# Recurrent remainders, wider ScalarE operations, first loads and filler products in a two-block network

### What does this kernel compute?

```python
def first_block(x, ...):          # two layers
    x = x + attn_conv_mixer(rms_norm(x, norm_mix[0]))    # window attention beside a gated convolution
    x = x + swiglu(rms_norm(x, norm_ffn[0]))             # hidden width 3584
    x = x + recurrent_mixer(rms_norm(x, norm_mix[1]))    # see below
    x = x + moe_swiglu(rms_norm(x, norm_ffn[1]))         # 8 experts, 2 for each token
    ...
def recurrent_mixer(h, ...):
    y, x = split(h @ w_in);  y = gelu(y)
    xc = causal_depthwise_conv(x, conv_w) + conv_b
    r, i = sigmoid(xc @ ga_w + ga_b), sigmoid(xc @ gx_w + gx_b)   # per head of 128
    a = exp(-8 * r * softplus(-lam));  b = sqrt(1 - a * a) * (i * xc)
    hs = scan(h[t] = a[t] * h[t-1] + b[t])
    return (y * hs) @ w_out
def second_block(x, ...):         # two layers: three kinds of attention or gating, merged, then swiglu
    ...
    return rmsnorm(x, final_norm)
```

### What was edited?

Five things change. The remainders of channels 0 to 2 stand earlier in VectorE's order (`RL`). ScalarE's Relu takes two channels at once, Sqrt four, and the Gelu of channels 0 to 3 is one operation. At the start the first norm weights come as a 128 x 1024 array, already repeated for each partition, right behind the first input tile and ahead of one weight piece; the rest waits for the input tile, and TensorE runs ten products of zeros. Between the two halves of the experts' choice TensorE runs five products whose result nobody reads, and the counts go ahead of the gather. Some forty numbers in `skip` change, in the norms, the experts and the second block.

```diff
+        ZERO = at("ZERO", [128, 256], F32, base + 57344)
...
+        rq, rsq, rgl = signal("rq", range(4)), signal("rsq", range(2)), signal("rgl", [0])
...
+        def RL(m):
+            return 73 + 2 * m if m < 3 else RO(m) + 2
...
             e.dma_start(X[:, 0, :], A["x"][tile(0), :]).then_inc(x_in[0], 16)
+            e.dma_start(G[:, 0, :], A["gain0"]).then_inc(gain_in[0], 16)
+            pieces_to(1)
             e.dma_start(CST[:, 0:128], A["cst"][:, 0:128]).then_inc(id_in, 16)
-            gains(0)
+            e.wait_ge(x_in[0], 16)
             pieces_to(3)
...
             def hy():
+
+                e.wait_ge(*zero.of(0))
+                for _ in range(10):
+                    e.matmul(B[4][:, 0:256], lhsT=ZERO[:, 0:128], rhs=ZERO[:, :], start=True, stop=True)
                 e.wait_ge(id_in, 16)
...
             def m_sums(t):
                 emptied(2 + t, p1.of(t))
-                e.wait_ge(*mk.of(t))
                 if t:
                     e.matmul(B[3][:, 0:8], lhsT=cst(C_ONES, 128), rhs=MK[:, 0:8], start=True, stop=False)
+
+                    for h in range(5):
+                        e.matmul(B[0][:, :], lhsT=XNH[:, 0, 0:128], rhs=XNH[:, 0, 0:512], start=True, stop=True)
+                e.wait_ge(*mk.of(t))
...
                 m_sums(1)
-                for q in range(2):
-                    for _ in m_quarter(0, q):
-                        pass
                 emptied(6, cnt.of(0))
...
                 r.then_inc(*cnt_mm.by(0))
+                for q in range(2):
+                    for _ in m_quarter(0, q):
+                        pass
...
-                yield from skip(RO(m) + 2 - RN(m))
+                yield from skip(RL(m) - RN(m))
                 e.wait_ge(*rhi.of(m))
                 e.tensor_tensor(rOLO[:, m, :], rY[:, m, :], R(rOHI[:, m, :]), ALU.subtract).then_inc(*rlo.by(m))
...
-                e.wait_ge(*rth.of(m))
-                e.activation(rM[:, m, :], rM[:, m, :], ACT.Relu, scale=-1.0).then_inc(*rq.by(m))
+                if m % 2:
+                    e.wait_ge(*rth.of(m))
+                    e.activation(rM[:, m - 1:m + 1, :], rM[:, m - 1:m + 1, :], ACT.Relu, scale=-1.0).then_inc(*rq.by(m // 2))
                 yield from skip(RS(m) - RC(m) - 8)
-                e.wait_ge(*rq.of(m))
-                e.activation(rM[:, m, :], rM[:, m, :], ACT.Sqrt).then_inc(*rsq.by(m))
+                if m % 4 == 3:
+                    e.wait_ge(*rq.of(m // 2))
+                    e.activation(rM[:, m - 3:m + 1, :], rM[:, m - 3:m + 1, :], ACT.Sqrt).then_inc(*rsq.by(m // 4))
...
-                    e.wait_ge(*ryv.of(m))
-                    e.activation(rY[:, m, :], rY[:, m, :], ACT.Gelu_apprx_tanh).then_inc(*rgl.by(m))
+                    if m == 3:
+                        e.wait_ge(*ryv.of(3))
+                        e.activation(rY[:, 0:4, :], rY[:, 0:4, :], ACT.Gelu_apprx_tanh).then_inc(*rgl.by(0))
...
             def m_hidden(x, cb):
-                yield from skip(7)
+                yield from skip(8)
...
             def k_job(l, t):
                 yield from skip(73 + 7 * t)
-                yield from skip(4)
+                yield from skip(3)
```

More of the change, by code:

```diff
@@ L526, in gain @@
             return gain_in[s % 2], 16 * (s // 2 + 1)
-        mhalf = signal("mhalf", [0])
+        mhalf, zero = signal("mhalf", [0]), signal("zero", [0])
         sq, ms, rs = (signal(k, norms, T) for k in ("sq", "ms", "rs"))
@@ L552, in program @@
         rxb = signal("rxb", range(4, 8))
[L553 to L556, removed]
+        rc0, rth, ri, rp, rex, ryv, rp2, rhi, rlo = (
+            signal(k, CH) for k in ("rc0", "rth", "ri", "rp", "rex", "ryv", "rp2", "rhi", "rlo"))
+        rq, rsq, rgl = signal("rq", range(4)), signal("rsq", range(2)), signal("rgl", [0])
+        rgm, rc, rsc = signal("rgm", CH, on=hqt), signal("rc", CH, on=hkd), signal("rsc", CH, on=hmx)
         rsig = signal("rsig", CH, H, on=hvc)
@@ L762, in DS @@
         def DS(u):
-            return (212, 218, 222, 226, 231, 240, 245, 249)[u]
+            return (214, 218, 222, 226, 231, 240, 245, 249)[u]
         def sync(e):
@@ L884, in gated @@
                 yield from skip(RS(m) + 6 - RC(m) - 17)
-                e.wait_ge(*rsq.of(m))
+                e.wait_ge(*rsq.of(m // 4))
                 e.wait_ge(*ri.of(m))
@@ L888, in gated @@
                 yield from skip(RO(m) - RS(m) - 7)
-                e.wait_ge(*(rgl if m < 4 else ryv).of(m))
+                e.wait_ge(*(rgl.of(0) if m < 4 else ryv.of(m)))
                 e.wait_ge(*rsc.of(m))
@@ L1156, in m_slots_later @@
             def m_slots_later(x):
-                yield from skip(25)
+                yield from skip(20)
                 m_slots(x)
             def m_hidden(x, cb):
-                yield from skip(7)
+                yield from skip(8)
                 e.wait_ge(*mhm.of(x, cb))
@@ L1166, in m_combine @@
             def m_combine(x, h):
-                yield from skip(18)
+                yield from skip(16)
                 for t, b in ((0, 7), (1, 5 + h)):
@@ L1175, in m_combine @@
                              stop=True).then_inc(*mcm.by(x, h, t))
-                    yield from skip(2)
+                    yield from skip(1)
             def m_second():
@@ L1244, in experts @@
                 r.then_inc(*cnt_mm.by(0))
+                for q in range(2):
+                    for _ in m_quarter(0, q):
+                        pass
                 def first_slots():
-                    yield from skip(5)
+                    yield from skip(6)
                     m_slots(0)
@@ L1321, in c_job @@
             def c_job(l, t):
-                yield from skip(85 + 3 * t)
+                yield from skip(86 + 3 * t)
                 e.wait_ge(*cmr.of(l, t))
@@ L1327, in b_job @@
             def b_job(l, k, t):
-                yield from skip((109, 131)[k] + 12 * t)
+                yield from skip((108, 131)[k] + 12 * t)
                 yield from skip(8)
@@ L1363, in cmp_job @@
                     r.then_inc(*pcs_.by(l, t))
-                    yield from skip(6)
+                    yield from skip((6, 6)[t])
                     e.wait_ge(*pcz.of(l, t))
@@ L1433, in x_job @@
             def x_job(l, c, t):
-                yield from skip(6)
+                yield from skip(7)
                 e.wait_ge(*gm.of(l, 2, c, t))
@@ L1549, in norm_job @@
             def norm_job(s, t):
-                yield from skip(1)
+                yield from skip(2)
                 scale(s, t)
                 spread(s, t)
-                yield from skip(3)
+                yield from skip(2)
                 split(s, t, 0)
@@ L1566, in half_job @@
                     if t == 0:
-                        yield from skip(9)
+                        yield from skip(7)
                         rest_of(t, h)
@@ L1572, in half_job @@
                 if h:
-                    yield from skip(11)
+                    yield from skip(7)
                     scale(s, t)
@@ L1649, in hy @@
             def hy():
+                e.memset(ZERO[:, :], 0.0).then_inc(*zero.by(0))
                 e.memset(MHALF, -0.5).then_inc(*mhalf.by(0))
@@ L1841, in m_onehots @@
             def m_onehots(x):
-                yield from skip(64)
+                yield from skip(86)
                 for k in range(2):
@@ L1853, in m_gather @@
             def m_gather(x):
-                yield from skip(16)
+                yield from skip(21)
                 for q in range(4):
@@ L1860, in m_weight_later @@
             def m_weight_later(x):
-                yield from skip(28)
+                yield from skip(39)
                 m_weight(x)
@@ L1876, in m_combine @@
             def m_combine(x, h):
-                yield from skip(10)
+                yield from skip(8)
                 e.wait_ge(*my.of(x, h))
@@ L1880, in m_combine @@
                                        ALU.subtract).then_inc(*myl.by(x, h))
-                yield from skip(14)
+                yield from skip(6)
                 for t, b in ((0, 7), (1, 5 + h)):
@@ L1990, in g_job @@
             def g_job(l):
-                yield from skip(42)
+                yield from skip(40)
                 e.wait_ge(*gsq.of(l))
@@ L2005, in g_job @@
                     r.then_inc(*goc.by(l, t))
-                    yield from skip(2)
+                    yield from skip(0)
                     e.wait_ge(*ghi_.of(l, t))
@@ L2052, in k_job @@
                                 ALU.add).then_inc(*krp.by(l, t))
-                yield from skip(5)
+                yield from skip(4)
                 e.wait_ge(*khi.of(l, t))
@@ L2060, in c_job @@
             def c_job(l):
-                yield from skip(77)
+                yield from skip(78)
                 e.memset(CM[:, 0:384], 0.0).then_inc(*cz.by(l))
@@ L2110, in cmp_job @@
                     e.tensor_tensor(p3, p3, b8(mx), ALU.subtract).then_inc(*pcx.by(l, t))
-                    yield from skip(3)
```

(20 more changed lines are left out.)

### What did one profiled run look like?

How to read it: one execution, slowest core, us unless ns; L and a number is a source line. 1 busy time by engine, 2 the same in 40 slices (tenths; PEclk the granted TensorE clock), 3 DMA queues, 4 the chain that set the end, 5 groups by cost and what they waited for, 6 DMA issues and landing times.

```text
span 2370.6 us, 30651 instructions
## 1 busy us (share of the span) xinstructions
PE 2321.0 (98%) x11318; PEld 1918.4 (81%) x11318; DVE 1777.8 (75%) x2428; ACT 1477.0 (62%) x2022; POOL 45.0 (2%) x56
## 2 busy tenths in 40 slices
PE   8999998999999999999999999999999999999998
PEld 7888888888888888878888887877888888778887
DVE  6765557798989898989899896877755568777553
ACT  5554448677777777777777784665454356655442
POOL 0000003000000000000000000000000000000000
PEclk9999999999999999999999999999999999999999
DMA  7465554799999999999999995733565556345552
GB/s 280 134 213 187 186 171 159 257 365 366 367 345 354 373 362 339 362 358 351 348 351 372 360 340 182 225 131 125 179 216 184 180 172 222 116 150 180 190 183 79
DMA packets 164171, 593.29 MB, mean 250 GB/s; under 512 B 18481, under 2 KB 19249, under 8 KB 163889
## 3 DMA queue, kind: packets, MB, share of 16 engines
q1 hardware_dynamic: 164016, 591.27, 70.7%
HBM read 590.15 MB, written 1.05 MB: 249 GB/s over the span
## 4 chain that ended last, share of the span: by engine, by line
PE 92%; DVE 4%; ACT 2%; issue 1%; DMA 0%; POOL 0%; SPq 0%; DVEq 0%; POOLq 0%; ACTq 0%
PE B L944 27%; PE B L946 27%; PE B L945 27%; PE B L970 4%; DVE RAWR L1508 1%; PE B L961 1%; ACT WHR L2254 1%; PE B L962 1%; PE B L963 1%; PE B L1137 1%; PE B L1399 1%; PE B L1457 0%; PE B L1459 0%; PE B L1458 0%; DMA RAW<-in_hy_q 0%
## 5 line engine op out<-in xcount | busy, mean ns | idle before, releaser
L1508 DVE TENSOR_TENSOR RAWR<-RAW,WHR 128x1024 fp32r<-128x1024 f32 x894 | 1048.1, 1215 | 230.4 <-ACT WHR L2254 228.8
L2254 ACT CAST WHR<-RAW 128x1024 fp32r<-128x1024 f32 x894 | 901.7, 1047 | 168.8 <-PE B L946 161.9
L944 PE MATMUL B<-WHR,XHI 128*128 128x512 f32 (+2 forms) x1968 | 775.3, 394 | 3.3 <-issue 1.8
L946 PE MATMUL B<-WHR,XLO 128*128 128x512 f32 (+2 forms) x1968 | 759.5, 386 | 0.0
L945 PE MATMUL B<-RAWR,XHI 128*128 128x512 f32 (+2 forms) x1684 | 647.9, 385 | 0.0
L944 PEld LDWEIGHTS B<-WHR,XHI 128*128 128x128 f32 x1968 | 372.5, 189 | 75.5 <-issue 3.6
L946 PEld LDWEIGHTS B<-WHR,XLO 128*128 128x128 f32 x1968 | 371.6, 189 | 76.2
L945 PEld LDWEIGHTS B<-RAWR,XHI 128*128 128x128 f32 x1684 | 319.0, 189 | 57.8
L1508 DVE TENSOR_TENSOR XRAWR<-XRAW,WHR 128x1024 fp32r<-128x1024 f32 x212 | 247.6, 1216 | 9.8 <-ACT WHR L2254 9.6
L2254 ACT CAST WHR<-XRAW 128x1024 fp32r<-128x1024 f32 x212 | 216.5, 1050 | 28.9 <-PE B L946 28.1
L944 PE MATMUL B<-WHR,mHI 128*128 128x512 f32 x448 | 176.8, 395 | 0.0
(11 more groups left out here) (371 smaller groups left out, 2680.8 us busy)
## 6 DMA issues: line engine op xcount, KB each, us to landing
RAW<-in_m_u SPq DMA_DIRECT2D x155, 512.0 KB, 5.3
RAW<-in_m_d SPq DMA_DIRECT2D x154, 512.0 KB, 5.4
RAW<-in_m_g SPq DMA_DIRECT2D x151, 512.0 KB, 5.3
XRAW<-in_m_g SPq DMA_DIRECT2D x73, 512.0 KB, 5.3
XRAW<-in_m_d SPq DMA_DIRECT2D x70, 512.0 KB, 5.4
XRAW<-in_m_u SPq DMA_DIRECT2D x69, 512.0 KB, 5.3
RAW<-in_b_mg SPq DMA_DIRECT2D x48, 512.0 KB, 3.5
RAW<-in_b_g SPq DMA_DIRECT2D x44, 512.0 KB, 3.5
```

The source lines that it names most:

```text
L944: e.matmul(B[b][:, 0:w.n], lhsT=xh, rhs=wh, start=w.start, stop=False)
L946: i = e.matmul(B[b][:, 0:w.n], lhsT=xl, rhs=wh, start=False, stop=w.fin)
L1508: e.tensor_tensor(rawr(j)[:, 0:c], raw(j, c), R(WHI[:, j % NHI, 0:c]), ALU.subtract).then_inc(*lo.by(j))
L2254: e.copy(WHI[:, j % NHI, 0:c], raw(j, c)).then_inc(*hi.by(j))
```

### How fast was the old version?

| what | value |
|---|---|
| median of 3 runs | 2364.56 us (2364.41 to 2365.83) |
| profiled execution | 2372.44 us, its span 2370.6 us |
| granted TensorE clock, mean | 0.991 |
| TensorE (PE) busy | 2321.0 us, 98% |
| VectorE (DVE) busy | 1777.8 us, 75% |
| ScalarE (ACT) busy | 1477.0 us, 62% |
| GpSimd (POOL) busy | 45.0 us, 2% |
| DMA | 593.29 MB, mean 250 GB/s |
| chain that ended last | TensorE 92%, VectorE 4%, ScalarE 2%, issue 1% |

### What was predicted before the run?

The prediction took TensorE, busy 98% of the span, to bound the kernel. Its terms 3 + 6 + 1.5 + 1 = 11.5 us were taken off, giving 2353 us, range 2344 to 2360 us.

### Faster or slower?

The edit hardly moved the run time (-0.23%).

The changed kernel takes 2361.4 us (median of 15 runs, 2359.25 to 2364.31); the kernel before, run beside it, takes 2368.03 us (15 runs, 2364.41 to 2370.41). The ratio is 0.9977 (95% interval 0.9971 to 0.9984): faster by 0.23%, where 2353 us within 2344 to 2360 us had been forecast. Medians differ by 6.6 us; the ratio alone gives 0.0023 x 2368.03 = 5.4 us.

A forecast was written before the change was run, and what follows sets the result against it.

The forecast's parts named there:

- the same sum: All terms together: start 3, recurrent block 6, experts' choice 1.5, changed positions 1, in all 11.5 us off.
- the recurrent block's term: Recurrent block: earlier remainder 4 us, clock staying up 2 to 3 us, counted as 6 us because VectorE stays full.
- The start: Kernel start: earlier norm weights about 2 us, faster early products up to 3 us, mostly eaten by normalisation; 3 us counted.
- The remainder moved ahead: Recurrent block: first remainder, moved ahead with wider ScalarE operations, should end near 401.2 instead of 405.07 us: 4 us.
- The clock: Recurrent block: if TensorE's clock stays up, some 2 to 3 us of half pace go too.
- VectorE's later remainders: Recurrent block: these were expected to hold TensorE, one reason for counting only 6 us there.
- The experts' choice: Experts' choice: fillers fit TensorE's gap and counts leave the path, 1.5 us if the clock rises sooner.
- The changed `skip` numbers: Positions changed elsewhere in the kernel meet short waits: 1 us of either sign, counted as a gain in the sum.
- The way to the other side: VectorE stops at early remainders, delays scans of channels 5 to 7; retuned positions add waits: 2370 us; chance of slower 0.04.

### Why was the prediction wrong?

**The main cause.** The kernel became 6.6 us faster by the medians and 5.4 us by the ratio, and the largest part of it is the new start: the first norm no longer waits for its weights, and the first product comes at 9.98 to 10.69 us instead of 11.86 and 13.22 us. Alone in the old kernel it gave 3.5 us (2364.55 beside 2368.01 us, ratio 0.9986, 0.9977 to 0.9995). With the old start put back into the changed kernel 1.8 us of the gain were left by the medians (2364.71 beside 2366.5 us) and none by the ratio (1.0000, 0.9991 to 1.0009). The shorter recurrent block comes next: put back, it left a gain of 3.5 us (2362.99 beside 2366.5 us, ratio 0.9990, 0.9981 to 0.9999), and the router came 2.0 us later. With the old positions 4.4 us were left (ratio 0.9985) and with the old choice of the experts 5.6 us (0.9977), neither of which the times tell from the whole change. The parts do not add up: measured so, the four cost 4.8 + 3.1 + 2.2 + 1.0 = 11.1 us, more than the 6.6 us that there are, and each interval is about 2 us wide to either side.

**The direction and its reason were right.** The forecast was that TensorE bounds the kernel, so that time taken from its waits is won. What the start saved arrived at the end; of the waiting taken from the recurrent block about half did.

**The base was low.** The forecast took 11.5 us off 2364.56 us, the median of three runs. Over 15 runs the same kernel has a median of 2368.03 us. 3.5 us of the 8.4 us between 2353 and 2361.4 us come from that. From 2368.03 us the same sum gives 2356.5 us, still 4.9 us too low, and most of this is the recurrent block's term.

**The start: 3 us forecast, 3.3 to 3.5 us came where it was alone.** The term was right: earlier weights were to bring the first product about 2 us forward, and products of zeros were to lift TensorE's pace, most of which the second input tile's normalisation would take back. Its size hangs on how the loads land: in two traces with the old order the norm waited 3.04 and 1.53 us for its weights. The first twelve products took 5.3 and 4.6 us with the old start and 3.1 to 4.2 us with the new, but the first 24 took 9.2 and 8.2 us against 7.5 to 9.4 us, so little of the pace was left, as forecast. No run took the zero products away alone, so that they are the reason for the faster pace is likely and not shown.

**The recurrent block: 6 us forecast, 1.8 to 3.0 us came by the traces. This is the step that failed.** The block takes 64.10 us with the change, and 65.90, 66.47 and 67.06 us in the three traces with its old form. It had two parts. The remainder moved ahead was to save 4 us of TensorE's wait, and the wait did fall from 6.09 to 2.32 us, which is 3.8 us. The clock was to stay up and add two to three. It fell to 0.50 (1.2 GHz) all the same after the shorter wait. And in the new form the clock was not what mattered: with ten products filling that wait it stayed at 1.00 and the router's first product came at 424.67 us, against 424.40 us without them. Over the five traces of the new form its mean over the output product ran from 0.87 to 1.00, and the block took 64.02 to 64.28 us.

At full pace TensorE ran into the next owners of its inputs: 1.58 and 0.55 us for ScalarE, which empties two banks by Gelu only after casts that wait on GpSimd, and 1.1 us for VectorE, where the residual sum stands behind 4.62 us of weight splits. The forecast had taken something off for VectorE's later remainders; the waits shown belong to ScalarE's order and, later, to the residual sums. Seen from the other side, the long wait had been half free: put back, it added 3.8 us ahead of the output product and only 1.8 us to the whole block (65.90 against 64.10 us).

**The experts' choice: 1.5 us forecast, not measurable.** Five filler products between the two halves of the choice were to raise the clock sooner. They began at 429.08 us, when the clock was already falling behind the small router products (0.64 on average from 428 to 430 us), ran at half pace (2.48 us for five), and took the place of waiting: router to first gather 8.36 us with them, 8.55 us without. Without them TensorE waits 2.23 and 0.98 us there, both for VectorE's chain of small operations.

**The changed `skip` numbers: 1 us of either sign forecast.** With the old ones put back the ratio to the kernel before was 0.9985 (0.9976 to 0.9994) against 0.9977 (0.9971 to 0.9984) for the whole change, which the intervals do not tell apart. In the traces the experts take 980.6 to 981.9 us with the new numbers and 983.3 to 984.9 us with the old, about 2 us.

**The way to the other side came only in part.** It was that VectorE stops at the early remainders, merely moves the 6 us wait, and that the new numbers add waits in both later layers: 2370 us. VectorE did stop for the first high half (0.99 us), but the block became shorter. The new numbers did add waits behind the experts (15.4 against 13.8 us of TensorE's waits from 1445 us on), but from the last combining product of the experts to the end it takes 935.2 to 938.8 us with the new numbers and 936.6 to 937.2 us with the old, two ranges that overlap.

**The pair of profiles flattered the change.** It differs by 13.2 us where the times differ by 6.6. Part of the rest is low clock that only one execution had: in the profiled run of before the clock averaged 0.79 between 1060 and 1068 us, while in the same stretch of the experts in the changed kernel, and in the run with only the new start, it stayed at 1.00. The recurrent output product, too, saw the clock at 0.50 in the changed kernel (398 to 400 us) and at 1.00 with only the start put back (398 to 406 us), with the same code in this block. At the start of the kernel the slow products differ in the same way. The Trainium skill ("TensorE: Matmul & The Clock Gate", Part 1: The HAM clock gate) calls their number at the start of one and the same kernel "run-variable". The trace agrees: of two kernels with the same old start, one kept a spacing of 0.43 us for twelve products and the other for seven, though the rows record a clock of 1.00 there.

### What carries over to other kernels?

When a wait of the bounding engine is removed, follow each of the inputs and output buffers it needs next, in each engine's fixed order; here 3.8 us of removed waiting was worth about 2 us, since the next wait stood six products behind. Here filler work that kept the clock up gained nothing, as other engines then held TensorE; test with the gap filled before counting the clock's share. Where the difference sought is 0.3%, take the base from many runs of the same rounds, since its median moved from 2366.5 to 2368.03 us between rounds, and stage lengths from several traces, as one pair of profiles was off by a factor of two.

### What did the runs show of the hardware?

The same first loads in the same order let the first norm operation start 1.4 us apart in two executions (8.94 and 7.55 us). In kernels that share the code of a stage the granted clock fell at different places, and a fall need not cost anything: from its first gate product to its last output product the recurrent block took 64.02 us with the clock at 1.00 throughout the output product and 64.10 us with a fall to 0.50. The clock also fell without an idle TensorE: between 426 and 430 us of the changed kernel TensorE shows as busy throughout, with small router products among the rest, and the clock averaged 1.00 in the first half and 0.64 in the second.
